# An mLSTM gate job folded into an o block, and that block visited tokens-first at a seam between two stages

## The chip, the cores and the metric

The kernel runs on one NeuronCore of a Trainium2 chip, as one program. The metric is the device time of one execution in microseconds (us). Five engines work side by side, each through its own list of instructions in order: TensorE (PE in the profile; its weight loads are PEld), VectorE (DVE), ScalarE (ACT), GpSimd (POOL) and SyncE (SP, which here only issues transfers). They wait for each other through semaphores.

## The reference

Two transformer blocks run one after the other on 256 tokens of width 2048, in float32. The first block ends in an expert layer (each token draws 16 rows of a table for each of 8 heads; with two groups of 128 tokens that is 256 gathers of one row for each token of a group). The second block begins with an RMS norm and one wide projection, whose columns are split:

```python
h = rms_norm_2(x, mix_norm_g[l])
p = h @ w_in[l]
(lru_x, lru_z, ml_u, ml_o, ml_z, ml_i, ml_f,
 mo_q, mo_k, mo_v, mo_z) = jnp.split(p, SPLIT_POINTS, axis=-1)
...
ig = (ig_pre.astype(jnp.float32) + bi).transpose(0, 2, 1)          # ml_i, 4 columns
lf = jax.nn.log_sigmoid(fg_pre.astype(jnp.float32) + bf)...        # ml_f, 4 columns
h = jax.nn.sigmoid(o.astype(jnp.float32))... * h                   # ml_o, 768 columns
return (hn.reshape(B, T, ML_W) * jax.nn.silu(z...))                # ml_z, 768 columns
```

## The kernel before

**Projections.** A projection is a stream of weight chunks (class `Stream`). A chunk is two 128-row slices of a weight block (`DEEP = 2`), so a block over the 2048 inputs is 8 chunks. Chunks go round 8 slots of the buffer `ring`. For each chunk SP loads the raw weights, ACT writes their rounded part (`act.activation(high(c), raw(c), ACT.Copy)`, L497), DVE the remainder (L519), and PE multiplies three times for each slice and group: high by high, high by low, low by high. In a "feat" job the weights are the stationary operand and 256 tokens stream (L551); in a "tok" job a group of 128 tokens is stationary, in two groups, and the weight columns stream (L554). A slot is free for its next load when PE has visited its chunk for all groups. ACT copies finished blocks out of the PSUM banks (`take_out`, L445), five chunks behind its own splitting.

**Ticks.** Work that runs beside the stream (`Beside`: the mix norm, LRU, mLSTM, attention) is written as generators that yield ticks. Two chunks make a tick. ACT and DVE do the work of a tick 6 chunks ahead of PE's count (`AHEAD = 3` ticks).

**Order of jobs in the second block.** `gates` is a feat job of 72 padded columns with `deep=8`, so 2 chunks; it holds ml_i and ml_f. Then `lru` (2 blocks of 512 columns, 16 chunks), `ml_u` (2 of 384), `ml_oz` (tok, 3 blocks of 512 columns, 24 chunks: o and z), `mo_v`, `mo`, `out2`, and the memory attention. PE turns the gates from features to tokens by two transposes in tick 2.

**The seam.** In the expert layer (`peer`) a gather by POOL brings one row for each of 128 tokens, 1 MB of "down" and 1 MB of "up" in all; 16 gathers are a unit (one head, one token group), and the gathers are called rows here, numbered 0 to 255; DVE takes the dot product with the down half (L2071), ACT makes a weight and a diagonal (L1741 to L1749), PE adds the up half through the diagonal into banks 0 to 3 (L1644). Tokens 0-127 are finished by unit 8 of 16, and their part of the next norm (`hi` and `lo`, the halves that the projection reads) is nearly done when the last units run. Row `END` = 254 is added by L1655, and row 255 by DVE (L2086), straight into the residual of tokens 128-255, four pieces of 512 columns. From there the norm of tokens 128-255 is a chain: ACT squares each piece (L1845), DVE sums (L2090, L2091), ACT takes the root (L1848), DVE inverts (L2093), both scale the rows (L1852, L2097), PE turns them (L599), ACT and DVE take them out as high and low (L603, L607), eight 128x128 pieces at a time. Before the change PE fills its wait with 46 transposes whose result nobody reads (`stay_busy`, L1661), and the first chunk of the projection waits until half of the lows are there: `stream.chunks[n].needs = [(low, KC // 2 * (n + 1))]`.

SP starts the first four chunk loads after row 254 and all up parts of the last two rows have landed, and the next four when the banks are read out (`ended`). It then writes the residual to DRAM (`residual_away`, 2 MB) when the rows are turned.

## Time and profile before

| | |
|---|---|
| runs | 2249.84, 2250.82, 2250.99 us (median 2250.82) |
| profiled execution | 2249.5 us, its span 2247.6 us |
| PE busy | 2041.4 us (91% of the span) |
| DVE busy / ACT busy | 1291.3 us / 818.3 us |
| span up to the seam | 1752 us |
| span of the second block | 1752 to 2247.6 us |

Times in rows are in us from the start of the span. "Busy" counts an engine's instructions and not its waits. A matmul row's length is longer than its share of the pipe, since matmuls overlap: the pace of PE is read from the distance of starts.

### The profile page before, as it was taken

Reading aid. Unit: us, or ns where it says so; the run is one execution under the profiler, and the core shown is the slowest. Engines: PE = TensorE matmul, PEld = TensorE weight load, DVE = VectorE, ACT = ScalarE, POOL = GpSimd, SP = SyncE. Lnnn points to the kernel's source line nnn. Section 1 sums busy time; section 2 is a strip of 40 time slices with the busy share of each in tenths; the row PEclk is TensorE's granted clock in tenths of the full one; section 3 lists DMA queues with packets and bytes.
Section 4 is the critical chain, followed back from the end, with each engine's and each line's share of the span. In section 5 each row is a group of like instructions: output and inputs, shape, how many; then the busy total and the mean of one; then the engine's idle time right before and its main releaser. Section 6 shows DMA issues by size and latency. Waiting matters only on the chain.

```text
span 2247.6 us, 21949 instructions
## 1 busy us (share of the span) xinstructions
PE 2041.4 (91%) x8197; PEld 1335.4 (59%) x8197; DVE 1291.3 (57%) x2056; ACT 818.3 (36%) x1783; POOL 277.8 (12%) x271
## 2 busy tenths in 40 slices
PE   8999999999889889977788898899877999999998
PEld 6888888755444444432233344444332898999887
DVE  6555565655554554654665564565564766475555
ACT  6455565412212212212222221222331655355555
POOL 0000000021222222111121112212112100000000
PEclk9999999999999999999999999999999999999999
DMA  7555566699999999999999999999999756467653
GB/s 249 158 163 165 168 200 234 247 404 425 427 427 427 428 426 426 428 425 428 428 407 428 428 428 427 427 425 427 427 422 426 272 159 180 126 192 209 189 178 121
DMA packets 90778, 729.51 MB, mean 325 GB/s; under 512 B 10512, under 2 KB 11536, under 8 KB 53680
## 3 DMA queue, kind: packets, MB, share of 16 engines
q0 software_dynamic: 37440, 536.89, 56.5%
q1 hardware_dynamic: 53232, 191.23, 26.4%
q8 instruction: 64, 1.05, 0.2%
q14 instruction: 42, 0.34, 0.0%
HBM read 723.89 MB, written 4.19 MB: 324 GB/s over the span
## 4 chain that ended last, share of the span: by engine, by line
PE 53%; DMA 30%; DVE 10%; issue 3%; ACT 3%; POOL 0%; DVEq 0%; POOLq 0%; SPq 0%; ACTq 0%
DMA ring<-in_peer_rows_dram,work 30%; PE bank L554 25%; PE bank L1644 13%; PE bank L551 9%; DVE ring L2071 7%; PE bank L1606 1%; ACT work L1749 1%; ACT work L1742 1%; ACT work L1741 0%; PE bank L1193 0%; PE bank L1217 0%; PE bank L1557 0%; DVE ring_r L519 0%; DVE act_r L778 0%; DVE work L1956 0%
## 5 line engine op out<-in xcount | busy, mean ns | idle before, releaser
L1644 PE MATMUL bank<-ring,work 128*128 128x512 f32 x2032 | 953.7, 613 | 185.2 <-ACT work L1749 182.3
L1644 PEld LDWEIGHTS bank<-ring,work 128*128 128x128 f32 x2032 | 373.2, 193 | 678.4 <-issue 379.3
L519 DVE TENSOR_TENSOR ring_r<-ring,ring_r 128x1024 fp32r<-128x1024 f32 (+2 forms) x300 | 335.5, 1145 | 289.5 <-ACT ring_r L497 289.1
L2071 DVE CUSTOM_DVE_ANT_1 ring<-ring,mix_t 128x2048 f32<-128x2048 f32 x128 | 293.4, 2292 | 291.5 <-DMA ring<-in_peer_rows_dram,work 291.3
L2071 DVE CUSTOM_DVE_ANT_0 ring<-ring,mix_t 128x2048 f32<-128x2048 f32 x128 | 293.4, 2292 | 264.8 <-DMA ring<-in_peer_rows_dram,work 264.5
L1882 POOL DMA_INDIRECT ring<-in_peer_rows_dram,work x254 | 264.0, 1039 | 1464.3 <-PE bank L1644 928.9
L1741 ACT ACTIVATE work<-work 128x1 f32<-128x1 f32 x256 | 51.9, 203 | 973.2 <-DVE work L2071 973.1
L554 PE MATMUL bank<-ring_r,mix_r 128*128 128x512 f32 (+1 forms) x1152 | 364.5, 392 | 0.0
L497 ACT ACTIVATE ring_r<-ring 128x1024 fp32r<-128x1024 f32 (+2 forms) x300 | 289.3, 995 | 166.8 <-DMA ring<-in_w_out_dram 52.0
L554 PE MATMUL bank<-ring_r,act_r 128*128 128x512 f32 (+1 forms) x768 | 268.7, 384 | 0.0
L554 PEld LDWEIGHTS bank<-ring_r,mix_r 128*128 128x128 f32 x1152 | 214.4, 188 | 43.0 <-issue 1.8
L551 PE MATMUL bank<-act_r,ring_r 128*128 128x256 f32 (+1 forms) x1136 | 217.0, 286 | 2.1 <-DVE mix_r L607 2.1
L551 PEld LDWEIGHTS bank<-act_r,ring_r 128*128 128x128 f32 (+1 forms) x1136 | 179.7, 191 | 3.2 <-DVE mix_r L607 2.3
L551 PE MATMUL bank<-mix_r,ring_r 128*128 128x256 f32 (+1 forms) x688 | 179.9, 285 | 1.9 <-DVE ring_r L519 1.9
L554 PEld LDWEIGHTS bank<-ring_r,act_r 128*128 128x128 f32 x768 | 142.9, 188 | 25.5
L1606 PEld LDWEIGHTS bank<-act_t,h 128*128 128x128 f32 x512 | 96.8, 190 | 62.0 <-issue 53.8
L1606 PE MATMUL bank<-act_t,h 128*128 128x256 f32 x512 | 129.9, 379 | 0.7 <-DVE x_res L1903 0.7
L551 PEld LDWEIGHTS bank<-mix_r,ring_r 128*128 128x128 f32 (+1 forms) x688 | 125.1, 189 | 2.5 <-DVE act_r L778 2.3
L1749 ACT ACTIVATE work<-const,work 128x128 f32<-128x128 f32 x255 | 102.4, 401 | 8.3
L554 PE MATMUL bank<-ring_r,h_r 128*128 128x512 f32 x288 | 83.3, 394 | 0.0
L1742 ACT ACTIVATE work<-work 128x1 f32<-128x1 f32 x256 | 75.4, 295 | 8.3
L554 PEld LDWEIGHTS bank<-ring_r,h_r 128*128 128x128 f32 x288 | 53.9, 188 | 11.4
(438 smaller groups left out, 1344.4 us busy)
## 6 DMA issues: line engine op xcount, KB each, us to landing
ring<-in_w_in_dil_dram SPq DMA_DIRECT2D x72, 512.0 KB, 3.5
ring<-in_w_out_dram SPq DMA_DIRECT2D x64, 512.0 KB, 3.6
ring<-in_w_in_mo_dram SPq DMA_DIRECT2D x48, 384.0 KB, 3.3
h<-in_w_query_dram SPq DMA_DIRECT2D x14, 1024.0 KB, 12.2
ring<-in_w_in_gla_dram SPq DMA_DIRECT2D x24, 512.0 KB, 3.6
ring<-in_w_in_ml_oz_dram SPq DMA_DIRECT2D x24, 512.0 KB, 3.6
h<-in_xa_wkv_dram SPq DMA_DIRECT2D x8, 1024.0 KB, 22.0
ring<-in_w_in_lru_dram SPq DMA_DIRECT2D x16, 512.0 KB, 5.5
```

The costliest lines, as they stand in the source:

```text
L497: act.activation(high(c), raw(c), ACT.Copy).then_inc(k.weights_high, 1)
L519: dve.tensor_tensor(low(c), raw(c), plain(high(c)), ALU.subtract).then_inc(k.weights_low, 1)
L551: m = pe.matmul(bank[0:job.m, 0:T], w[:, q, g * job.m:(g + 1) * job.m], a[:, q, :], start=start, stop=stop)
L554: m = pe.matmul(bank[:, 0:job.cols], a[:, q, g * P:(g + 1) * P], w[:, q, :], start=start, stop=stop)
L1606: m = pe.matmul(bank[:, f * T:(f + 1) * T], a, w, start=kc == 0, stop=kc == KC - 1)
L1644: m = pe.matmul(B[c][:, :], diag[:, d % 2, :], slots[:, slot_of(d), 1, c * 512:(c + 1) * 512], start=first, stop=last)
L1741: step(act.activation(gelu[:, p, j:j + 1], dots[:, p, j:j + 1], ACT.Gelu_apprx_tanh))
L1742: weighed = act.activation(coef[:, p, j:j + 1], gelu[:, p, j:j + 1], ACT.Copy, scale=gates[:, p, j:j + 1])
L1749: act.activation(diag[:, d % 2, :], k.c("ident"), ACT.Copy, scale=coef[:, p, j:j + 1]).then_inc(diag_ready, 1)
L1882: pool.indirect_dma_start(slots[:, slot_of(d), :, :].rearrange("p a b -> p (a b)"), None, ins["peer_rows"], bass.IndirectOffsetOnAxis(ap=r ...
L2071: dve.tensor_tensor_reduce(row, row, xn[t], 1.0, 0.0, ALU.mult, ALU.add, dots[:, p, j:j + 1]) \
```

## The change

- The gates' 8 columns become columns 384 to 391 of a first o block. The job `gates` is now a tok job of one block, 392 columns, 8 chunks; `ml_oz` has 3 blocks of 384 columns instead of 512. The gates leave the bank by an ACT copy of 8 columns, and the two transposes of them are gone.
- `FRONT`: PE visits chunks 0 to 7 for tokens 0-127, then chunks 0 to 7 for tokens 128-255. The mix norm's turns stand after the sixth of these 16 visits (`TURNS_AT = 3`).
- `EARLY = 3`: chunks 0 to 2 are split into high and low inside the tail of the expert layer. Chunks 0 and 1 are loaded when row 252 is added, 2 and 3 when row 253 is added, 4 to 7 after `ended`.
- `TAKES`: ACT and DVE take the turned rows out before chunk 8 and before chunk 9.
- `stay_busy` is removed. `lag` = 3 ticks keeps the jobs behind the front at the ticks they had.

```diff
+EARLY = 3
+FRONT = tuple((n, t) for t in range(NT) for n in range(SLOTS))
+TURNS_AT = 3
+TAKES = ((8, range(8)), (9, range(8, KC)))
...
     def visits(self):
-        order = [(c, range(c.job.groups)) for c in self.chunks[:len(self.chunks) - self.apart]]
+        first, last = len(self.front) // NT, len(self.chunks) - self.apart
+        order = [(self.chunks[n], (t,), i / NT) for i, (n, t) in enumerate(self.front)]
+        order += [(self.chunks[n], range(self.chunks[n].job.groups), n) for n in range(first, last)]
...
+    def tick(self, p):
+
+        return p / PER_TICK - self.lag
...
-            for need in c.needs:
+            for need in c.needs if 0 in groups else c.late_needs:
                 pe.wait_ge(*need)
...
 def mix_norm_beside(k, norm, beside, stream, away, spilled, clear, name="norm_mix"):
     def scalar(act):
-        for half in range(2):
-            yield -AHEAD + 0.5 * (half + 1)
-            for kc in range(8 * half, 8 * half + 8):
+        for place, kcs in TAKES:
+            yield stream.tick(place) - AHEAD
+            for kc in kcs:
...
     def tensor(pe):
-        yield 0
+        yield stream.tick(TURNS_AT)
...
-    for n in range(2):
-        stream.chunks[n].needs = [(low, KC // 2 * (n + 1))]
+    stream.chunks[0].needs = [(norm.acc_out, NT * 4 - 3)]
+    stream.chunks[1].needs = [(norm.acc_out, NT * 4 - 2)]
+    for n in range(SLOTS):
+        stream.chunks[n].late_needs = [(low, DEEP * (n + 1))]
...
 def peer(...):  # sync
+        sp.wait_ge(added, END - 1)
+        for p in range(2):
+            upcoming.load(sp, p)
+        sp.wait_ge(added, END)
+        for p in range(2, SLOTS // 2):
+            upcoming.load(sp, p)
         for i in range(DEPTH):
             sp.wait_ge(row_in[i], 16 * (UNITS * K // DEPTH))
         for i in range(4):
             sp.wait_ge(up_in[i], 16)
-        sp.wait_ge(added, END)
-        upcoming.start(sp, SLOTS // 2)
         sp.wait_ge(ended, 4)
...
-        def stay_busy():
-            pe.wait_ge(first_lows, 1)
-            for _ in range(IDLE_TURNS):
-                pe.transpose(norm.turned_at(0), k.x3[:, 0, 0:P], k.c("ident"))
...
         k.load_sqrt(act)
+        act.wait_ge(added, END)
+        upcoming.split_high(act, 0)
         for c in range(4):
+            if c == 2:
+                upcoming.split_high(act, 1)
             act.wait_ge(acc_out, 5 + c)
...
+        upcoming.split_high(act, 2)
         act.wait_ge(tail_meaned, 1)
...
         for kc in range(4, 12):
-            m = norm.take_low(dve, 0, kc)
-        m.then_inc(first_lows, 1)
+            norm.take_low(dve, 0, kc)
+        upcoming.split_low(dve, 0)
         dve.wait_ge(last_coef, 1)
         for c in range(4):
+            if c == 2:
+                upcoming.split_low(dve, 1)
...
+        upcoming.split_low(dve, 2)
         dve.wait_ge(tail_rooted, 1)
...
-    gates = Job(ins["w_in_ml_gates"], "feat", lambda b, g: mem.gates_t, from_mix, m=GATE_M, keep=8, deep=KC // 2)
+    gates = Job(ins["w_in_ml_gates"], "tok", lambda b, g: mem.oz[:, g, 0:384], from_mix)
+    gates.beside_cols = lambda g: mem.gates[:, g, :]
...
-    ml_oz = Job(ins["w_in_ml_oz"], "tok", lambda b, g: mem.oz[:, g, b * 512:(b + 1) * 512], from_mix)
+    ml_oz = Job(ins["w_in_ml_oz"], "tok", lambda b, g: mem.oz[:, g, (b + 1) * 384:(b + 2) * 384], from_mix)
```

The lists below are each engine's instructions in program order, with what they wait for in brackets. Some semaphores are given back and used again, and then print under their first name: in PE's rows of the new kernel `norm1_x_turned` is the mix norm's `low`, and in the old kernel `norm1_x_high` is. `weights_low` is DVE's split of a chunk. `ring_r_49` is the rounded weights, `act_r_50` the norm's high half, `mix_r_51` its low half.

PE at the seam, before, from the last matmul of row 254 to the first of the projection:

```order
L1655 MATMUL bank3<-ring,work 128x512
L1661 MATMUL bank4<-const,x_res 128x128 [waits peer_first_lows]
L1661 MATMUL bank4<-const,x_res 128x128 x45
L599 MATMUL bank4<-const,h 128x128 [waits norm_scaled_act,norm_scaled_dve,first_cleared]
L599 MATMUL bank4<-const,h 128x128 x3
L599 MATMUL bank5<-const,h 128x128 x4
L599 MATMUL bank6<-const,h 128x128 [waits norm_scaled_act,norm_scaled_dve]
L599 MATMUL bank6<-const,h 128x128 x3
L599 MATMUL bank7<-const,h 128x128 x4
L551 MATMUL bank0<-act_r_50,ring_r_49 72x256 [waits group_added,weights_low,norm1_x_high]
```

PE at the same place in the changed kernel (bank 0 is tokens 0-127, bank 1 tokens 128-255; a visit is six of these matmuls):

```order
L1689 MATMUL bank3<-ring,work 128x512
L576 MATMUL bank0<-ring_r_49,act_r_50 128x392 [waits weights_low,group_added,peer_acc_out,first_cleared]
...
L576 MATMUL bank0<-ring_r_49,act_r_50 128x392 [waits weights_low,peer_acc_out]
...
L576 MATMUL bank0<-ring_r_49,act_r_50 128x392 [waits weights_low]
...
L621 MATMUL bank4<-const,h 128x128 [waits norm_scaled_act,norm_scaled_dve]
...
L621 MATMUL bank7<-const,h 128x128 x4
L576 MATMUL bank0<-ring_r_49,act_r_50 128x392 [waits weights_low]
...
L576 MATMUL bank1<-ring_r_49,act_r_50 128x392 [waits group_added,weights_low,norm1_x_turned]
```

The 46 idle transposes are gone, six visits stand ahead of the turns and two behind them, and eight visits for tokens 128-255 follow, each with a wait of its own for the lows.

ACT from its table load at the end of the expert layer, before:

```order
L219 ACT_TABLE_LOAD
L219 ACTIVATE sums<-const 128x1
L1845 ACTIVATE h,sums<-x_res 128x512 [waits peer_acc_out] x4
L1848 ACTIVATE sums<-sums 128x1 [waits peer_tail_meaned]
L1852 ACTIVATE h<-x_res,sums 128x512 [waits peer_tail_inverted]
L1852 ACTIVATE h<-x_res,sums 128x512
L497 ACTIVATE ring_r_49<-ring 128x576 [waits slot0_loaded,first_cleared]
L603 ACTIVATE act_r_50<-bank4,const 128x128 [waits norm1_const_in] x2
```

and in the changed kernel:

```order
L219 ACT_TABLE_LOAD
L219 ACTIVATE sums<-const 128x1
L373 ACTIVATE ring_r_49<-ring 128x784 [waits slot0_loaded,peer_added]
L1877 ACTIVATE h,sums<-x_res 128x512 [waits peer_acc_out] x2
L373 ACTIVATE ring_r_49<-ring 128x784 [waits slot1_loaded]
L1877 ACTIVATE h,sums<-x_res 128x512 [waits peer_acc_out] x2
L373 ACTIVATE ring_r_49<-ring 128x784 [waits slot2_loaded]
L1881 ACTIVATE sums<-sums 128x1 [waits peer_tail_meaned]
L1885 ACTIVATE h<-x_res,sums 128x512 [waits peer_tail_inverted]
L1885 ACTIVATE h<-x_res,sums 128x512
L373 ACTIVATE ring_r_49<-ring 128x784 [waits slot3_loaded,first_cleared]
```

Three splits of 784 columns now stand between the steps of the norm's chain; DVE has its three counterparts at the same steps.

ACT a little later in the changed kernel, where the turned rows are taken out (slot 0 here is its second use, by chunk 8):

```order
L373 ACTIVATE ring_r_49<-ring 128x784 [waits slot7_loaded]
L625 ACTIVATE act_r_50<-bank4,const 128x128 [waits norm1_ident_in] x2
...
L625 ACTIVATE act_r_50<-bank7,const 128x128 [waits norm1_ident_in] x2
L373 ACTIVATE ring_r_49<-ring 128x1024 [waits slot0_loaded]
L625 ACTIVATE act_r_50<-bank4,const 128x128 [waits norm1_x_turned,norm1_ident_in] x2
```

The split of chunk 8 stands between the two halves of the takes; in the old kernel the split of chunk 1 stood there.

## Rows read from the trace of the kernel before

**Rows 1.** Stretches: length, busy PE, PEld, DVE, ACT, POOL; clock, DMA share, GB/s.

```profile
1761.30:1768.50 7.20, 7.15 (x48) 7.15 (x49) 7.20 (x13) 5.54 (x11) 0.00 (x0) 0.76 1.04 407
1850.00:1884.00 34.00, 34.00 (x187) 29.53 (x186) 24.93 (x47) 19.62 (x33) 0.00 (x0) 1.00 0.67 200
```

**Rows 2.** Waits of PE from 1755 us on, first row: total, times, longest.

```profile
PE bank L551 <- DVE mix_r L607: 2.1, 1, 2.1
```

**Rows 3.** Timeline of PE in an `ml_oz` block, then a `mo_v` block.

```profile
1861.71 0.39 PE L554 MATMUL bank<-ring_r,mix_r 128*128 128x512 f32 x1
1862.39 0.39 PE L554 MATMUL bank<-ring_r,mix_r 128*128 128x512 f32 x1
...
1937.48 0.33 PE L554 MATMUL bank<-ring_r,mix_r 128*128 128x384 f32 x1
1938.00 0.33 PE L554 MATMUL bank<-ring_r,mix_r 128*128 128x384 f32 x1
```

**Rows 4.** Timeline of the seam, all engines.

```profile
1740.13 3.70 PE L1644 MATMUL bank<-ring,work 128*128 128x512 f32 x8 [1.20 <-ACT work L1749]
...
1746.60 2.29 DVE L2071 CUSTOM_DVE_ANT_0 ring<-ring,mix_t 128x2048 f32<-128x2048 f32 x1 [0.18 <-DMA ring<-in_peer_rows_dram,work]
...
1748.94 2.16 DVE L607 SCALAR_TENSOR_TENSOR mix_r<-bank,const,act_r 128x128 fp32r<-128x128 f32 x8
...
1749.48 1.28 ACT L219 ACT_TABLE_LOAD   x1
...
1751.59 1.41 DVE L2086 SCALAR_TENSOR_TENSOR x_res<-ring,work,bank 128x512 f32<-128x512 f32 x2 [0.49 <-issue]
...
1752.37 0.63 ACT L1845 ACTIVATE h<-x_res 128x512 f32<-128x512 f32 x1 [1.39 <-DVE x_res L2086]
...
1753.45 1.40 DVE L2086 SCALAR_TENSOR_TENSOR x_res<-ring,work,bank 128x512 f32<-128x512 f32 x2 [0.46 <-DMA ring<-in_peer_rows_dram,work]
...
1756.46 1.34 ACT L1852 ACTIVATE h<-x_res,sums 128x512 f32<-128x512 f32 x2 [0.23 <-DVE sums L2093]
...
1757.33 1.94 PE L599 MATMUL bank<-const,h 128*128 128x128 f32 x16
...
1761.35 0.68 PE L551 MATMUL bank<-act_r,ring_r 128*72 128x256 f32 x2 [2.09 <-DVE mix_r L607]
...
1768.58 0.40 PE L551 MATMUL bank<-act_r,ring_r 128*128 128x256 f32 x2
```

**Rows 5.** Groups by form, 1752 to 2100 us: splits and takes.

```profile
L519 DVE TENSOR_TENSOR ring_r<-ring,ring_r 128x768 fp32r<-128x768 f32 x80 | 74.2, 955 | 86.1 <-ACT ring_r L497 85.9
L497 ACT ACTIVATE ring_r<-ring 128x768 fp32r<-128x768 f32 x80 | 64.9, 840 | 52.6 <-DMA ring<-in_w_in_mo_dram 25.7 <-DMA ring<-in_w_in_mo_v_dram 16.8 <-DMA ring<-in_w_in_ml_u_dram 10.1
L519 DVE TENSOR_TENSOR ring_r<-ring,ring_r 128x1024 fp32r<-128x1024 f32 x49 | 57.9, 1221 | 28.2 <-ACT ring_r L497 28.2
L497 ACT ACTIVATE ring_r<-ring 128x1024 fp32r<-128x1024 f32 x49 | 50.0, 1062 | 19.9 <-DMA ring<-in_w_in_ml_oz_dram 14.9 <-DMA ring<-in_w_in_lru_dram 4.2 <-DMA ring<-in_w_out_dram 0.6
```

**Rows 6.** The 512 KB loads of `ml_oz`, from issue to landing.

```profile
DMA to landing us min/median/max: 3.4/3.6/5.0
```

**Rows 7.** A 2 MB weight load among the row fetches: SP, then DVE.

```profile
1434.16 0.80 SPq L1447 DMA_DIRECT2D h<-in_xa_wkv_dram  x2
...
1436.02 2.29 DVE L2071 CUSTOM_DVE_ANT_0 ring<-ring,mix_t 128x2048 f32<-128x2048 f32 x1 [2.61 <-DMA ring<-in_peer_rows_dram,work]
...
1442.47 2.29 DVE L2071 CUSTOM_DVE_ANT_0 ring<-ring,mix_t 128x2048 f32<-128x2048 f32 x1 [4.15 <-DMA ring<-in_peer_rows_dram,work]
...
1449.84 2.29 DVE L2071 CUSTOM_DVE_ANT_0 ring<-ring,mix_t 128x2048 f32<-128x2048 f32 x1 [5.07 <-DMA ring<-in_peer_rows_dram,work]
```

**Rows 8.** PE in the same stretch, and the granted clock around it.

```profile
1445.82 3.70 PE L1644 MATMUL bank<-ring,work 128*128 128x512 f32 x8 [1.82 <-ACT work L1749]
...
1453.19 5.40 PE L1644 MATMUL bank<-ring,work 128*128 128x512 f32 x8 [2.81 <-ACT work L1749]
...
1455.00:1457.00 2.00, 2.00 (x4) 0.96 (x3) 1.35 (x1) 0.00 (x0) 0.00 (x0) 0.50 0.98 418
```

More of the change, by code:

```diff
@@ L274, in __init__ @@
         self.apart = False
-        self.needs = []
+        self.needs, self.late_needs = [], []
 class Stream:
-    def __init__(self, k, order, first_slot, banks=range(8), late_banks=None, apart=0, runs=None):
+    def __init__(self, k, order, first_slot, banks=range(8), late_banks=None, apart=0, runs=None, front=(), early=0, lag=0):
         self.k, self.chunks, self.taken, self.started = k, [], {}, 0
+        self.front, self.early, self.lag = front, early, lag
         open_blocks, turn = {}, 0
@@ L358, in load, with parts, split_high, split_low @@
         self.started = p + 1
+    def parts(self, p):
+        c = self.chunks[p]
+        n = c.job.deep * c.job.cols
+        return self.k.pieces[:, c.slot, 0:n], self.k.pieces_r[:, SLOTS + c.slot, 0:n], self.k.pieces_r[:, c.slot, 0:n]
+    def split_high(self, act, p):
+        raw, high, low = self.parts(p)
+        act.wait_ge(*self.chunks[p].loaded)
+        act.activation(high, raw, ACT.Copy).then_inc(self.k.weights_high, 1)
+    def split_low(self, dve, p):
+        raw, high, low = self.parts(p)
+        dve.wait_ge(self.k.weights_high, self.chunks[p].n + 1)
+        dve.tensor_tensor(low, raw, high.bitcast(F32), ALU.subtract).then_inc(self.k.weights_low, 1)
     def start(self, sp, count=SLOTS):
@@ L442, in take_out @@
             else:
[L443 removed]
+                cols = job.cols
+                if job.beside_cols is not None:
+                    dst = job.beside_cols(g)
+                    cols -= dst.shape[-1]
+                    eng.activation(dst, k.banks[i][:, cols:job.cols], ACT.Copy)
+                src = k.banks[i][0:job.keep, 0:T] if job.kind == "feat" else k.banks[i][:, 0:cols]
                 scale = 1.0 if job.scale is None else job.scale[:, g:g + 1]
@@ L458, in at_tick @@
     def at_tick(at, p):
-        at(p / PER_TICK)
+        at(stream.tick(p))
     def sync(sp):
@@ L467, in sync @@
                 stream.load(sp, p)
-        rest(len(chunks) // PER_TICK - AHEAD)
+        rest(stream.tick(len(chunks)) - AHEAD)
         if upcoming is not None:
@@ L493, in scalar @@
             if p < len(chunks):
-                c = chunks[p]
-                act.wait_ge(*c.loaded)
-                act.activation(high(c), raw(c), ACT.Copy).then_inc(k.weights_high, 1)
+                if p >= stream.early:
+                    stream.split_high(act, p)
             for n in parts_at(p)[1:]:
                 split_high(act, n)
-        rest(len(chunks) // PER_TICK)
+        rest(stream.tick(len(chunks)))
         if follow is not None:
@@ L515, in vector @@
             if p < len(chunks):
-                c = chunks[p]
-                dve.wait_ge(k.weights_high, c.n + 1)
-                dve.tensor_tensor(low(c), raw(c), plain(high(c)), ALU.subtract).then_inc(k.weights_low, 1)
+                if p >= stream.early:
+                    stream.split_low(dve, p)
             for n in parts_at(p)[1:]:
                 split_low(dve, n)
-        rest(len(chunks) // PER_TICK)
+        rest(stream.tick(len(chunks)))
         if follow is not None:
@@ L559, in tensor @@
                         m.then_inc(k.slot_used, 1)
-        rest(len(stream.visits()) // PER_TICK)
+        rest(stream.tick(len(chunks)))
         if follow is not None and follow.tensor is not None:
@@ L634, in vector @@
     def vector(dve):
-        for half in range(2):
-            yield -AHEAD + 0.5 * (half + 1)
-            for kc in range(8 * half, 8 * half + 8):
+        for place, kcs in TAKES:
+            yield stream.tick(place) - AHEAD
+            for kc in kcs:
                 dve.wait_ge(high, kc // 2 * 2 + 2)
@@ L2144, in __init__ @@
         self.eights = [area.take(8) for _ in range(3)]
-        self.gates_t = area.take(T, parts=8)
+        self.gates = shaped(area.take(T)[:, 0:NT * 8], NT, 8)
         self.bd = area.take(3, MLC, P)
@@ L3040, in memory_beside @@
     first = stream.at(mem_q, 0)
-    at = lambda n: (first + n) / PER_TICK
+    at = lambda n: stream.tick(first + n)
     x_hi, x_lo = shaped(k.mix_r[:, :], KC, T), shaped(k.act_r[:, :], KC, T)
```

43 lines of the change are left out of this document (17 added, 26 removed).

## The prediction, written before the changed kernel was run

> **What bounds the kernel now.** I read the stretches first. From 1761.3 us PE is busy in nearly the whole of every stretch, 34.00 of 34.00 us in the one where `ml_oz` runs, at full granted clock [rows 1], and the longest wait in PE's list from there to the end is the 2.1 us in front of the first projection matmul [rows 2]. So the second block is a row of PE work without gaps, and a microsecond of matmuls taken out of it is a microsecond of the kernel, and one put in costs the same. The seam is bound by something else: in the timeline the last dot product starts at 1746.60, the last two pieces of the residual wait for a transfer until 1753.45, the rows are scaled from 1756.46, turned from 1757.33, and PE starts the projection at 1761.35 [rows 4]. That is a chain through DVE and ACT. The change touches both: it shortens the PE row, and it puts PE work and more DVE and ACT work into the chain.
>
> **Columns taken out.** In an `ml_oz` block the starts of matmuls three apart are 0.68 us apart at 512 columns; in `mo_v` they are 0.52 us apart at 384 [rows 3]. That is 0.227 and 0.173 us each, 0.0533 less. `ml_oz` has 24 chunks of 12 matmuls, 288 in all: 15.4 us less. The two transposes of the gates go too (16 such took 1.94 us [rows 4]): 0.2 us less.
>
> **Columns put in.** The new block has 96 matmuls of 392 columns. At the same slope that is 0.177 us each, 1.06 us for a visit of six, 17.0 us for 16 visits. The old gates took 7.2 us, from 1761.35 to the first LRU matmul at about 1768.5 [rows 4], at a granted clock of 0.76 [rows 1], so 5.5 us of them were work. The whole change is -15.6 us plus the delay of that first LRU matmul. I work out this delay.
>
> **Rows arrive later.** Two loads of 0.4 MB now start when row 252 is added, at 1743.8 [rows 4], while the down part of row 255 is still under way (its dot product waits for it until 1746.60). Where a 2 MB load was issued at 1434.16 among row fetches, the dot products, which come every 4.9 us otherwise (a fetch of 2.1 MB at 426 GB/s [rows 8]), were 6.45 us apart, so 1.55 us late after 8.3 us: the load took a fifth of the transfer time; the next was 7.37 us behind, a third [rows 7]. A fifth to a third of 2.7 us is 0.5 to 0.9 us; I take 0.7. Bounds: 0, and 1.9 us (all 0.8 MB ahead of the row at 426 GB/s). The Trainium skill (DMA: Bandwidth & Descriptors, "SWDGE vs HWDGE vs iDMA") says that each engine goes round robin between its software and hardware queues; with even shares the row would be the full 1.9 us late and the sum 1.2 us higher. The trace shows a smaller share, so I stay with 0.7.
>
> **The tail with three splits in it.** A split of 784 columns takes ACT 0.83 us and DVE 0.95 us, by the means at 768 columns, 64.9/80 and 74.2/80 [rows 5]. With the dot product 0.7 late, DVE's eight lows (2.16 us) end at 1751.8; ACT has its table and its small root at 1751.7, splits chunk 0 until 1752.5, DVE until 1753.6, so the first piece of the residual starts at 1753.65 instead of 1751.59. Two pieces end at 1755.05. The square of a piece starts 0.78 us after the piece (1752.37 after 1751.59) and takes 0.73 with its read-out, so ACT is free at 1755.9, splits chunk 1 until 1756.7, DVE until 1757.8; the third piece starts there instead of 1753.45. Its late transfer, 0.46 us of wait before, is covered even if the loads hold it up 2 us. From third piece to scaling it was 3.0 us (1753.45 to 1756.46); chunk 2's splits add about 1.35 us, since DVE's stands before its reciprocal: scaling at 1762.15 instead of 1756.46 [rows 4]. ACT scales 1.3 us and then splits chunk 3 (1764.3), DVE too (1765.3). Chunks 4 to 7 follow at DVE's 0.95 us: 1766.3, 1767.2, 1768.2, 1769.1.
>
> **PE in the front.** Visits 0 to 2 run singly at about 1754.5, 1757.9 and 1762.0, and cost nothing, since nobody waits for them. From visit 3 (1765.4) PE has work. Its clock will be down: behind a wait of 2.1 us the clock was 0.76 over the next 7.2 us, which cost 1.7 us [rows 1, 4]; behind one of 2.8 us eight matmuls took 5.40 us instead of 3.70, at a clock of 0.50 in one stretch [rows 8], again 1.7 us. I charge 1.7 us (bounds 0 and, if it stays low, the third rival). Visits 3 to 5: 1765.4 + 3.2 + 1.7 = 1770.3. Turns (1.94 us): 1772.2. Visits 6 and 7: 1774.4. Call this X.
>
> **A wait between the halves.** The visits for tokens 128-255 begin at X; the first four need the first eight takes, done at about 1773.5. The fifth needs take 9 and 10, and those stand on ACT and DVE behind the split of chunk 8 (the last listing). Chunk 8 goes into slot 0, which is free when chunk 0 has had its second visit: X + 1.06. Then the load (3.6 us [rows 6]), ACT's split (1.02), DVE's (1.18) [rows 5], two takes (0.6) and some 0.35 us of handovers: X + 7.8. PE arrives at X + 4.2 and waits 3.6 us. Bounds by the shortest and longest landing, 3.4 and 5.0 us: a wait of 3.4 to 5.0. Behind that wait the clock falls again: 1.7 us, by the same rows. Queued behind PE's wait are only its own visits; queued behind ACT's wait for chunk 8 are the other eight takes. The block ends at X + 7.8 + 4.2 + 1.7 = 1788.1, against 1768.5: **19.6 us late**.
>
> **What I cost at nothing.** Bank 0 and 1 must be copied out before the third and fourth group of the first LRU chunk; ACT does it behind its splits of chunks 9 to 11, at about X + 11.5 to 12.5, just ahead of PE. The 2 MB write of the residual and the LRU tables are issued behind chunk 11's load; 4.2 MB at 407 GB/s [rows 1] are through some 10 us later, and chunk 12 is wanted only 11 us after the block's end. If either cover fails, it costs about a microsecond. In `ml_oz` DVE was busy 24.93 of 34 us [rows 1]; the same 11 chunks will take about 27 us and 22 us of DVE, 82%. I count no wait there.
>
> **The sum.** 19.6 - 15.6 = +4.0 us. The profiled execution took 2249.5 us (span 2247.6), 1.3 under the median of the three runs; it would be 2253.5, and the median 2254.8. A measurement of this kernel tells about 0.2% (4.5 us) from no change, so this is just inside no change.
>
> **Rivals.** (1) *The new work fits the wait after all.* If the clock stays up both times and the rows are not held up, 4.1 us go and the sum is -0.1. If besides the split of chunk 8 is not what the takes wait for, it is -3.7 us, and with a chain a little shorter than mine faster by over 0.2%. For it: after a wait of 1.82 us the clock held, eight matmuls taking 3.70 us [rows 8]. Against: the lists show the split of chunk 8 between the takes, and waits of 2.1 and 2.8 us both brought the clock down. Chance 0.22, of which 0.10 is faster. (2) *The shorter `ml_oz` chunks are not all gained*: the mLSTM chain on ACT and DVE is bound to ticks, a tick falls from 5.4 to 4.2 us, and from the point where a tick's DVE and ACT work (split included) is longer than that, PE waits. Price 0.3 to 0.6 us in each of 12 ticks: +8 to +11 us in all, slower. For it DVE's 82%; against it, `mo_v` chunks of 384 columns show no wait of PE [rows 2]. Chance 0.15. (3) *The clock stays low through the block*, PE being fed in pieces: visits 3 to 7 take 1.96 us each (392 columns at 1.2 GHz), the turns 3.9, the later visits 0.9 more each: about 10 us more, +14. The Trainium skill (TensorE: Matmul & The Clock Gate, "HAM oscillation") describes it: a matmul stream cut by waits falls to the low clock at each of them. The trace agrees as far as each of two waits brought one fall, but each time the clock came back while PE worked without a gap, and from visit 3 on it does. Chance 0.08.
>
> **Chances.** Forecast (a late chain, one wait of 3 to 5 us, two falls of the clock): 0.55, own range +1 to +7 us; about a third of it (0.19) lies above 4.5. Slower by over 0.2%: 0.19 + 0.15 + 0.08 = 0.42. Faster: 0.10. Within 0.2%: 0.36 + 0.12 = 0.48. The range leaves out the third rival, the top of the second and the far end of the first: 2247.5 to 2261.5.
>
> **What would show it.** Right: scaling of the rows 5 to 6 us later than before on DVE and ACT; PE's first visit of tokens 128-255 some 22 us after the last add; a wait of 3 to 5 us before the fifth of these, released by DVE's take; a clock near 0.5 in two places; the first LRU matmul about 20 us later; `ml_oz` at 2.08 us a chunk. Wrong: the first LRU matmul less than 15 us late (the sum turns negative), or waits of PE between `ml_oz` chunks.

## The result, and the profile after

| | before | after |
|---|---|---|
| time of the runs | 2250.92 us (2248.72 to 2252.83, 20 runs) | 2254.15 us (2251.84 to 2258.66, 20 runs) |
| ratio to before | | 1.0013, interval 1.0007 to 1.0019 |
| span of the profiled execution | 2247.6 us | 2251.4 us |

The change costs 3.2 us, 0.13%: it lies inside what was called no change, and 0.65 us from the forecast of 2254.8. Everything ahead of the seam is the same code in both kernels, and yet row 253's dot product starts at 1741.67 us in the one profile and at 1742.54 in the other (in the experiments up to 1747.51). So I measure all kernels from that dot product, the third from the last: first to the first matmul of the LRU projection, then from there to the end of the span. These two and their sum are the columns of the table of experiments.

PE's waits from 1755 to 1860 us in the changed kernel (total, times, longest), where before had one of 2.1 [rows 2]:

```profile
PE bank L576 <- DVE ring_r L379: 5.2, 3, 2.3
PE bank L576 <- DVE mix_r L629: 3.5, 1, 3.5
```

Up to the end the list has only three more, of 1.4, 0.5 and 0.3 us, none in `ml_oz`. PE's timeline shows where these stand; only rows with a wait, the turns and the first LRU matmul are shown (beside [rows 4]):

```profile
1751.82 1.98 PE L1689 MATMUL bank<-ring,work 128*128 128x512 f32 x4 [0.51 <-DMA ring<-in_peer_rows_dram,work]
1754.41 0.59 PE L576 MATMUL bank<-ring_r,act_r 128*128 128x392 f32 x2 [0.61 <-DVE x_res L2121]
1757.62 0.59 PE L576 MATMUL bank<-ring_r,act_r 128*128 128x392 f32 x2 [1.91 <-DVE ring_r L379]
1761.36 1.02 PE L576 MATMUL bank<-ring_r,act_r 128*128 128x392 f32 x2 [2.30 <-DVE ring_r L379]
1764.62 1.02 PE L576 MATMUL bank<-ring_r,act_r 128*128 128x392 f32 x2 [0.94 <-DVE ring_r L379]
...
1769.87 1.91 PE L621 MATMUL bank<-const,h 128*128 128x128 f32 x16
...
1781.69 0.62 PE L576 MATMUL bank<-ring_r,act_r 128*128 128x392 f32 x2 [3.50 <-DVE mix_r L629]
...
1787.62 0.40 PE L573 MATMUL bank<-act_r,ring_r 128*128 128x256 f32 x2
```

Then DVE and ACT at the same place: the last dot product, the splits that stand between the steps of the norm, the scaling, and the wait for chunk 8's load.

```profile
1747.52 2.29 DVE L2104 CUSTOM_DVE_ANT_0 ring<-ring,mix_t 128x2048 f32<-128x2048 f32 x1 [0.23 <-DMA ring<-in_peer_rows_dram,work]
...
1753.57 1.40 DVE L2121 SCALAR_TENSOR_TENSOR x_res<-ring,work,bank 128x512 f32<-128x512 f32 x2
1756.50 0.97 DVE L379 TENSOR_TENSOR ring_r<-ring,ring_r 128x784 fp32r<-128x784 f32 x1 [1.53 <-ACT ring_r L373]
1757.39 1.40 DVE L2121 SCALAR_TENSOR_TENSOR x_res<-ring,work,bank 128x512 f32<-128x512 f32 x2
...
1761.41 1.33 ACT L1885 ACTIVATE h<-x_res,sums 128x512 f32<-128x512 f32 x2 [1.02 <-DVE sums L2129]
...
1778.81 1.06 ACT L373 ACTIVATE ring_r<-ring 128x1024 fp32r<-128x1024 f32 x1 [6.13 <-DMA ring<-in_w_in_lru_dram]
```

And stretches (length, busy PE, PEld, DVE, ACT, POOL; clock, DMA share, GB/s):

```profile
1760.00:1768.00 8.00, 5.71 (x16) 5.19 (x17) 6.34 (x9) 5.45 (x9) 0.00 (x0) 0.50 0.34 127
1768.00:1770.00 2.00, 2.00 (x11) 1.97 (x11) 0.11 (x1) 0.00 (x0) 0.00 (x0) 0.78 0.00 0
1770.00:1781.00 11.00, 8.20 (x53) 7.87 (x51) 3.27 (x9) 4.37 (x14) 0.00 (x0) 1.00 0.44 119
...
1784.00:1786.00 2.00, 2.00 (x7) 2.00 (x7) 2.00 (x3) 1.50 (x3) 0.00 (x0) 0.51 0.97 414
...
1876.00:1910.00 34.00, 34.00 (x199) 33.69 (x198) 27.33 (x50) 20.50 (x37) 0.00 (x0) 1.00 0.62 181
```

The reader is to see three things. The clock is at its low level (0.50, 1.2 GHz) in 1760 to 1768 and again behind the 3.50 us wait. Between 1768 and 1770 no byte moves, and the same holds of all of 1765 to 1776: SP is waiting for a slot. And in `ml_oz` (last row) PE is busy all of 34 us while DVE is busy 27.33.

From row 253's dot to the first LRU matmul it now takes 45.08 us instead of 26.91 (+18.17), and from there to the end 463.78 instead of 479.02 (-15.24): +2.93 us.

### The profile page after: what moved, and what is told of

Read it like the earlier page. It is cut to its first block, busy times and chain, and to the rows that moved or that the text cites. A ratio compares the mean times of both kernels' runs of the same rounds, so it can differ in the third digit from the quotient of the medians.

```text
span 2251.4 us, 21980 instructions
## 1 busy us (share of the span) xinstructions
PE 2033.7 (90%) x8197; PEld 1338.8 (59%) x8197; DVE 1290.4 (57%) x2062; ACT 817.6 (36%) x1792; POOL 285.7 (13%) x271
## 4 chain that ended last, share of the span: by engine, by line
PE 51%; DMA 32%; DVE 9%; ACT 3%; issue 3%; DVEq 0%; POOLq 0%; SPq 0%; ACTq 0%
DMA ring<-in_peer_rows_dram,work 31%; PE bank L576 24%; PE bank L1678 13%; PE bank L573 9%; DVE ring L2104 7%; PE bank L1640 1%; ACT work L1777 1%; ACT work L1770 1%; ACT work L1769 1%; DMA ring<-in_w_in_gla_dram 0%; DVE ring_r L379 0%; PE bank L1223 0%; PE bank L1247 0%; ACT ring_r L373 0%; PE bank L1591 0%
## 5 line engine op out<-in xcount | busy, mean ns | idle before, releaser
L379 DVE TENSOR_TENSOR ring_r<-ring,ring_r 128x1024 fp32r<-128x1024 f32 (+3 forms) x306 | 335.0, 1121 | 292.7 <-ACT ring_r L373 292.1
L1915 POOL DMA_INDIRECT ring<-in_peer_rows_dram,work x254 | 271.9, 1071 | 1457.2 <-PE bank L1678 924.3
L576 PE MATMUL bank<-ring_r,mix_r 128*128 128x512 f32 (+2 forms) x1184 | 371.9, 388 | 0.0
L373 ACT ACTIVATE ring_r<-ring 128x1024 fp32r<-128x1024 f32 (+3 forms) x306 | 288.9, 975 | 176.4 <-DMA ring<-in_w_out_dram 53.9
L576 PE MATMUL bank<-ring_r,act_r 128*128 128x512 f32 (+2 forms) x832 | 278.7, 373 | 9.3 <-DVE ring_r L379 5.2
L576 PEld LDWEIGHTS bank<-ring_r,mix_r 128*128 128x128 f32 x1184 | 221.8, 189 | 39.2 <-issue 1.8
L573 PE MATMUL bank<-act_r,ring_r 128*128 128x256 f32 (+1 forms) x1104 | 209.8, 285 | 0.0
L573 PE MATMUL bank<-mix_r,ring_r 128*128 128x256 f32 (+1 forms) x672 | 174.8, 284 | 1.7 <-DVE ring_r L379 1.7
L573 PEld LDWEIGHTS bank<-act_r,ring_r 128*128 128x128 f32 (+1 forms) x1104 | 174.4, 190 | 0.9 <-issue 0.5
L576 PEld LDWEIGHTS bank<-ring_r,act_r 128*128 128x128 f32 x832 | 155.7, 191 | 29.9 <-DVE ring_r L379 4.2
## 6 DMA issues: line engine op xcount, KB each, us to landing
h<-in_w_query_dram SPq DMA_DIRECT2D x14, 1024.0 KB, 12.4
```

The costliest lines, as they stand in the source:

```text
L373: act.activation(high, raw, ACT.Copy).then_inc(self.k.weights_high, 1)
L379: dve.tensor_tensor(low, raw, high.bitcast(F32), ALU.subtract).then_inc(self.k.weights_low, 1)
L573: m = pe.matmul(bank[0:job.m, 0:T], w[:, q, g * job.m:(g + 1) * job.m], a[:, q, :], start=start, stop=stop)
L576: m = pe.matmul(bank[:, 0:job.cols], a[:, q, g * P:(g + 1) * P], w[:, q, :], start=start, stop=stop)
L1915: pool.indirect_dma_start(slots[:, slot_of(d), :, :].rearrange("p a b -> p (a b)"), None, ins["peer_rows"], bass.IndirectOffsetOnAxis(ap=r ...
```

## The experiments

Twelve more kernels were timed. "Dot to LRU" and "LRU to end" are from one profiled execution of each. The seven kernels with the narrow `ml_oz` and no wait of PE in the LRU's first blocks agree in "LRU to end" within 0.6 us (463.78 to 464.33). The norm's chain scatters as much: with the same tail and late loads the scaling starts 14.79 us behind the dot in before, and 15.23 to 15.38 in f4, e2 and g3. So single profiles tell about 0.6 us apart. The times tell less, since most of their intervals are some 4 us wide. Against before, each sum lies within the interval of its ratio, but for f2 (+4.73 us by the sum, 0.0021).

| kernel | ratio to before, interval | dot to LRU | LRU to end | sum |
|---|---|---|---|---|
| before | | 26.91 | 479.02 | 505.93 |
| after | 1.0013, 1.0007 to 1.0019 | 45.08 | 463.78 | 508.86 |
| e1 takes together | 1.0011, 1.0002 to 1.0019 | 40.10 | 468.42 | 508.52 |
| e2 columns alone | 0.9991, 0.9983 to 1.0000 | 39.35 | 464.33 | 503.68 |
| e3 no early splits | 1.0019, 1.0009 to 1.0029 | 46.10 | 463.85 | 509.95 |
| e4 idle turns | 1.0001, 0.9992 to 1.0009 | 41.56 | 463.86 | 505.42 |
| f1 bank 0 early | 1.0014, 1.0005 to 1.0022 | 40.14 | 468.01 | 508.15 |
| f2 loads late | 1.0010, 1.0002 to 1.0019 | 46.78 | 463.88 | 510.66 |
| f3 bank 0 early, idle turns | 1.0003, 0.9995 to 1.0012 | 37.86 | 467.85 | 505.71 |
| f4 columns, fine needs | 0.9983, 0.9974 to 0.9991 | 37.32 | 464.02 | 501.34 |
| g1 both banks early | 1.0016, 1.0007 to 1.0025 | 40.31 | 469.22 | 509.53 |
| g2 both banks, idle turns | 1.0008, 0.9999 to 1.0017 | 37.82 | 469.47 | 507.29 |
| g3 before, fine needs | 0.9988, 0.9979 to 0.9997 | 24.25 | 479.84 | 504.09 |
| h1 write first | 0.9983, 0.9974 to 0.9992 | 37.84 | 463.85 | 501.69 |

### The parts of the change

**e1.** Both halves of the takes ahead of the split of chunk 8.

```diff
-TAKES = ((8, range(8)), (9, range(8, KC)))
+TAKES = ((8, range(8)), (8, range(8, KC)))
```

> The changed kernel with one edit: both halves of the takes stand ahead of the split of chunk 8, on ACT and on DVE. Theory A (PE's 3.5 us wait before the fifth visit of tokens 128-255 comes from the split of chunk 8 standing between the takes, and brings the second fall of the clock): the wait is gone, the clock stays up behind it, 3.5 + 1.7 = 5.2 us less than the changed kernel, so about 2249.0 us. Theory B (the wait only moves, since chunk 8 itself is not ready sooner and PE would wait in front of it): the wait reappears before the first LRU chunk, and the time stays within 1.5 us of the changed kernel.

The 3.5 us wait is gone, with the fall of the clock behind it, and the LRU starts 5.0 us earlier. But the total moves only 0.3 us, as theory B had it, though the new wait stands inside the first LRU chunk and not ahead of it. PE now waits 2.71 us at the LRU's third group for a bank that ACT has not copied out, and ACT stands behind its splits, whose loads are late. The timeline of both engines:

```profile
1786.41 1.06 ACT L373 ACTIVATE ring_r<-ring 128x1024 fp32r<-128x1024 f32 x1 [0.54 <-DMA ring<-in_w_in_lru_dram]
...
1787.43 0.48 ACT L471 ACTIVATE h<-bank 128x384 f32<-128x384 f32 x1
...
1787.96 0.50 PE L573 MATMUL bank<-act_r,ring_r 128*128 128x256 f32 x2 [2.71 <-ACT h L471]
```

So the wait between the halves was real, and a second one lay behind it.

**e2.** The columns of the change with the order, loads, splits, takes and idle transposes of before.

```diff
-FRONT = tuple((n, t) for t in range(NT) for n in range(SLOTS))
-TURNS_AT = 3
-TAKES = ((8, range(8)), (9, range(8, KC)))
+FRONT = ()
+TURNS_AT = 0
+TAKES = ((1, range(8)), (2, range(8, KC)))
...
+        stream.chunks[n].needs = [(low, KC // 2 * (n // 4 + 1))]
```

> The columns alone: gates in the o block as in the changed kernel, but each chunk visited once for both token groups, no splits and no loads inside the tail, the idle transposes back, takes around the split of chunk 1 as before. Theory A (columns saved are PE time saved, and the order of the front is what loses it): first LRU matmul about 11 us later than in the kernel before instead of 18 to 19, ml_oz 15.4 us shorter, so 4.4 us less than before (2246.5) and about 7.6 less than the changed kernel. Theory B (the saving in ml_oz is partly given back by waits there, and the new front is worth its cost): within 1 us of the kernel before or above the changed kernel.

2.25 us less than before by the profiles, ratio 0.9991 with 1.0000 as the end of its interval: half of what I expected. The LRU starts 12.4 us later, not 11, and from there to the end 14.7 us are gained, not 15.4. The waits are 0.69 us ahead of the turns (for ACT's scaling) and 2.48 us behind them (for the takes), where before had one of 2.09. By PE's timeline, rows with a wait:

```profile
1759.41 0.85 PE L621 MATMUL bank<-const,h 128*128 128x128 f32 x6 [0.69 <-ACT h L1881]
...
1763.83 0.63 PE L576 MATMUL bank<-ring_r,act_r 128*128 128x392 f32 x2 [2.48 <-DVE mix_r L629]
```

The part of the change that gains is the columns. The rest of it, which is the order by halves, the early loads and splits, and the idle transposes left out, loses 5.2 us against it (508.86 - 503.68).

**e3.** No early splits; the loads stay early.

```diff
-EARLY = 3
+EARLY = 0
```

(and the six calls of `split_high` and `split_low` in the tail are gone.)

> The changed kernel without the three splits in the tail of the expert layer: the tokens-first visits stay, chunks 0 to 7 are all split behind the scaling of the rows. Theory A (the late chain costs little, because PE was bound from the fourth visit on by DVE's pace of splits and then by its own low clock): scaling 5 us earlier, visits 0 to 5 run at one go from about 3 us after it, turns about 1 us earlier than in the changed kernel, so 1 us less (2253). Theory B (the splits in the chain delay the turns one for one): 4 to 5 us less.

A miss of both theories: 1.1 us more than after, and not 1 or 4 to 5 less. The scaling comes 17.02 us behind the dot, where before took 14.79 and after 18.87. Even with no split in the tail it is 2.2 us late, and DVE's rows show why (the pieces of the residual, which need the last up row):

```profile
1756.08 1.41 DVE L2113 SCALAR_TENSOR_TENSOR x_res<-ring,work,bank 128x512 f32<-128x512 f32 x2 [1.39 <-issue]
1759.27 1.40 DVE L2113 SCALAR_TENSOR_TENSOR x_res<-ring,work,bank 128x512 f32<-128x512 f32 x2 [1.78 <-DMA ring<-in_peer_rows_dram,work]
```

Of the 4.1 us by which the scaling is late in the changed kernel, the splits as such add 1.9 to what the loads cause; in exchange they have three visits done early.

**f2.** e3 with the loads where the kernel before has them.

```diff
-        sp.wait_ge(added, END - 1)
-        for p in range(2):
-            upcoming.load(sp, p)
-        sp.wait_ge(added, END)
-        for p in range(2, SLOTS // 2):
-            upcoming.load(sp, p)
         for i in range(DEPTH):
...
             sp.wait_ge(up_in[i], 16)
+        sp.wait_ge(added, END)
+        upcoming.start(sp, SLOTS // 2)
```

> This is the version without the early splits, with the weight loads issued where the kernel before issued them, behind the up parts of the last row. Theory A, what delays the scaling of tokens 128-255 is that the first weight loads share the DMA engines with the last up parts: the scaling starts 14.8 us behind row 253's dot as in the kernel before, not 17.0, and VectorE's residual adds have no wait of over 1 us between them. Theory B, it is the order of ScalarE's and VectorE's work: the scaling stays at 16.5 to 17.5. For the time either way: chunk 0 lands later, so the first visit stays near 20 us behind the dot, and the time changes by less than 1 us against the version with early loads, ratio to the kernel before 1.001 to 1.002.

The scaling is at 15.51: 1.5 of the 2.2 us go with the loads, 0.7 stay. Most of these 0.7 are the scatter of this chain and not a cost of the change: g3, e2 and f4, whose loads are late too, have it at 15.23 to 15.38, and DVE's wait for the last up row, 0.46 us in before, is 0.88 in e2, 1.17 in g3 and 1.28 here. So theory A holds for the scaling within that scatter, but not its bound of 1 us on that wait. The sum is 0.7 us longer than e3's and the ratio to before lower (1.0010 against 1.0019), so on the total nothing can be told.

### The clock

**e4.** After, with transposes that nobody reads in three of PE's waits.

```diff
+    def fill(pe):
+        for i, n in enumerate((16, 20, 18)):
+            yield stream.tick((i + 1) / NT)
+            for _ in range(n):
+                pe.transpose(norm.turned_at(0), k.x3[:, 0, 0:P], k.c("ident"))
```

> The changed kernel with 16, 20 and 18 idle transposes on PE ahead of the second, third and fourth front visit, about as long as the waits that stand there. Theory A (the clock falls because PE waits between single visits): the granted clock stays at its upper level through the visits for tokens 0-127, which are 1.7 us shorter; the second fall, behind the 3.5 us wait, remains; 1.7 us less than the changed kernel (2252.4). Theory B (what PE does in these gaps doesn't decide the clock, or DVE's splits are the bound there anyway): within 0.5 us of the changed kernel.

3.4 us less in this profile, twice what I expected, because both falls are gone: the stretches that had 0.50 and 0.51 in after have

```profile
1760.00:1768.00 8.00, 7.76 (x55) 7.29 (x53) 6.22 (x11) 5.77 (x9) 0.00 (x0) 1.00 0.46 173
...
1784.00:1786.00 2.00, 2.00 (x18) 2.00 (x17) 0.95 (x1) 0.69 (x3) 0.00 (x0) 1.00 0.98 418
```

although the wait between the halves is still there (3.48 us). From the dot to the turns e4 is 1.95 us shorter than after, and from the turns to the LRU 1.57: the prices of the two falls, 1.7 on average. That the first fall goes with the idle transposes comes back in f3, g2 and h1, whose fronts have it no more. That the second one goes with them isn't shown: it is one execution, and in e3 a wait of 3.43 us at the same place was followed by 0.50, although PE had worked for 16 us ahead of it without a wait.

**f3** is f1 (below) with the same transposes.

> The version with both takes together and bank 0 taken out early, with 16, 20 and 18 idle transposes ahead of visits 2, 3 and 4. If each fall of TensorE's clock costs what the two versions with and without the idle transposes showed (3.5 us for two falls, about 1.7 each), this one, which has one fall left in the block and none at the bank, is 1.7 to 2 us below the version without them: row 253's dot to the end 502.0 us, time about 2247, ratio to the kernel before 0.998. Rival: the idle transposes take as much as the clock gives back, and the two are within 0.7 us of one another.

2.4 us less than f1 by the sums, by the ratio 1.0003 against 1.0014. The clock in the front gives back 2.3 us up to the turns, a little more than in e4, and not the rival's nothing. The total I expected (502.0) was missed since the bank wait is still there, 2.5 us with a clock of 0.57 behind it.

### Where the gain goes

**f1.** ACT copies bank 0 out ahead of its split of chunk 8, on top of e1. (The lines by which `take_out` copies only the groups it is given are left out.)

```diff
+            if stream.front and p == SLOTS:
+                take_out(act, chunks[SLOTS - 1], (0,))
             for c in taken_at(p):
                 if not c.job.add and not c.job.taken_beside:
-                    take_out(act, c)
+                    take_out(act, c, (1,))
```

> This is the version with both takes of the residual ahead of chunk 8, and ScalarE's take-out of bank 0 moved ahead of the split of chunk 8 (that of bank 1 stays behind the split of chunk 11). Theory A, the 2.7 us wait of the LRU projection's third group for bank 0 comes only from where ScalarE issues that take-out: the wait is gone, the clock behind it stays up, and from row 253's dot to the end it takes 503.9 us where the version before took 508.5 (-4.6) and the kernel before 505.9; time about 2249, ratio to the kernel before 0.999. Theory B, TensorE is held there anyway by the late loads of chunks 8 to 11, beside the 2 MB residual write: the wait is renamed (to a split of chunk 8 or later), at least 2 us of it stay, and the time is 2252 to 2254.

0.4 us less. The wait moves from the third group to the fourth, from bank 0 to bank 1, and is 2.3 us instead of 2.7. Neither theory holds: the wait isn't renamed to a split, but it stays.

**g1.** Bank 1 too, ahead of the split of chunk 10.

```diff
-            if stream.front and p == SLOTS:
-                take_out(act, chunks[SLOTS - 1], (0,))
+            if stream.front and p in (SLOTS, SLOTS + 2):
+                take_out(act, chunks[SLOTS - 1], (p // 2 % 4,))
...
-                    take_out(act, c, (1,))
+                    take_out(act, c, ())
```

> As the version with bank 0 taken out early, with bank 1 taken out ahead of the split of chunk 10, not behind that of chunk 11. That run showed the wait moved from the LRU's third group (bank 0, 2.7 us) to its fourth (bank 1, 2.3 us). Theory A, ScalarE's place for the take-outs is all of it: the o block ends near 1783.5, bank 1 is out 0.6 us later, no wait is left there, the clock stays at 1.00 behind the block, and row 253's dot to the end falls from 508.15 to 504.5 us (2.3 of wait and 1.3 to 1.8 of slow clock); ratio to the kernel before 0.999. Theory B, the late loads of chunks 8 to 11 are the next bound: TensorE then waits 1 us or more for the split of chunk 9 or 10 and less than 1.5 us are gained.

No wait at the banks, and a clock of 1.00 behind the block, as theory A had it. But the total goes up, to 509.53: two other waits begin 12 and 25 us behind the LRU's start (1781.78), by PE's timeline:

```profile
1794.82 0.50 PE L577 MATMUL bank<-act_r,ring_r 128*128 128x256 f32 x2 [1.36 <-DVE ring_r L379]
1808.60 0.47 PE L577 MATMUL bank<-act_r,ring_r 128*128 128x256 f32 x2 [2.01 <-ACT h L473]
```

**g2** is g1 with the idle transposes as well.

> The same with the 16, 20 and 18 idle transposes ahead of visits 2, 3 and 4. By theory A 505.7 less 2.5 of wait and 1.3 to 1.8 of clock: 501.5 to 502 us from row 253's dot to the end, ratio to the kernel before 0.998, level with the version that changes only the columns and waits finely (501.3). By theory B at most 1.5 us are gained and it stays above 504.

The same two waits, 0.69 and 2.88 us, and 507.29. Here the chain can be read. SP's queue (start, time, transfers issued):

```profile
1772.21 3.47 SPq L360 DMA_DIRECT2D ring<-in_w_in_lru_dram  x4
1775.73 0.43 SPq L655 DMA_DIRECT2D residual_away<-x_res  x1
...
1780.23 17.95 SPq L360 DMA_DIRECT2D ring<-in_w_in_lru_dram  x10
```

and ACT's rows behind it:

```profile
1789.42 1.06 ACT L373 ACTIVATE ring_r<-ring 128x1024 fp32r<-128x1024 f32 x1 [6.94 <-DMA ring<-in_w_in_lru_dram]
...
1804.30 0.21 ACT L2706 ACTIVATE work<-work 128x8 f32<-128x8 f32 x1 [3.90 <-DVE work L2411]
```

Chunk 12's load stands behind four loads of 0.5 MB, the 2 MB write of the residual and 0.6 MB of tables. It was issued at 1780.23 and lands at 1789.4. So DVE's split of it is late, and so is the mLSTM's side work that stands behind it in DVE's list; ACT waits 3.90 us for that work (L2411), and ACT's copies of the LRU's first banks, behind this in its list, hold PE. And just ahead of all this nothing is moved at all (last columns: clock, DMA share, GB/s):

```profile
1768.00:1772.00 4.00, 4.00 (x28) 4.00 (x27) 3.69 (x15) 4.00 (x18) 0.00 (x0) 1.00 0.00 0
```

The order by halves frees the first slot only when the block is half done, and SP waits for it.

**h1.** g2 with the write issued as soon as the residual is whole.

```diff
-        yield 0
-        sp.wait_ge(turned, 4)
+        yield -2
+        sp.wait_ge(norm.acc_out, NT * 4)
         sp.dma_start(away, k.x[:, :]).then_inc(spilled, 16)
```

> As the version with both banks taken out early and the idle transposes, with the 2 MB write of the residual issued on SyncE's queue as soon as the residual is whole, ahead of the load of chunk 8; before, it stands behind the load of chunk 11 and ahead of that of chunk 12, when the 16 DMA engines are already full. The transfers of 1765 to 1772 are nearly nothing in that version, so there is room. Theory A, the order by token halves frees the weight slots about 8 us later, all loads from chunk 8 on stand in one queue with the 2 MB, and the splits of chunk 12 and the side work behind them on VectorE are late (the waits of 0.7 and 2.9 us in the LRU's blocks): with the write out of the way chunk 12 lands at least 3 us earlier, both waits go, the LRU projection to the end takes 464 us and not 469.5, and from row 253's dot to the end 502 us, ratio to the kernel before 0.998. Theory B, the write now delays the loads of chunks 4 to 7 or 8, or what is late is VectorE's and ScalarE's side work whatever the loads do: a wait of 2 us or more stays in the LRU's first block, and 505 us or more.

Both waits of PE are gone, LRU to end is 463.85, the sum 501.69, ratio 0.9983. PE's waits from 1748 to 1860 us are now

```profile
PE bank L580 <- DVE x_res L2132: 0.7, 1, 0.7
PE bank L1700 <- DMA ring<-in_peer_rows_dram,work: 0.5, 1, 0.5
PE bank L580 <- DVE ring_r L379: 0.4, 2, 0.3
```

and the split of chunk 12 starts 1786.91 - 1743.81 = 43.1 us behind the dot, where in g2 it was 1789.42 - 1741.61 = 47.8. The side work for which ACT waits (L2706) starts at 1800.91, 57.1 us behind the dot and not 62.7. Theory A holds: chunk 12 is 4.7 us earlier and 5.6 us are gained, with the change's order kept. These are about the two waits (0.69 and 2.88 us) and the fall of the clock to 0.50 that g2 had behind the second.

### The other way

**f4.** e2, with each chunk of the first block waiting for its own two k-chunks.

```diff
-        stream.chunks[n].needs = [(low, KC // 2 * (n // 4 + 1))]
+        stream.chunks[n].needs = [(low, DEEP * (n + 1))]
```

> The version that changes only the columns (order, loads and splits as before), with each chunk's visit waiting for its own two k-chunks of the residual's low parts and not for eight of them. Theory A, what is left on the path ahead of the block is the wait for the half of the takes (2.5 and 0.7 us, and the clock that falls behind it): both go, and from row 253's dot to the end it takes 500.5 to 501.5 us where the coarse waits took 503.7; ratio to the kernel before 0.998. Theory B, VectorE's takes are the bound, at about 0.25 us each: TensorE waits as long in small pieces, and the gain is under 1 us.

2.3 us less than e2, 4.6 less than before, ratio 0.9983. The wait of 2.5 us has become one of 0.9 for the takes and one of 0.6 for a split, and the clock is 1.00 throughout. The 0.7 us ahead of the turns, which I had expected to go too, are still there (0.59): they are for ACT's scaling, which no wait for the lows touches.

```profile
1760.06 1.94 PE L621 MATMUL bank<-const,h 128*128 128x128 f32 x16 [0.59 <-ACT h L1881]
1762.93 0.62 PE L576 MATMUL bank<-ring_r,act_r 128*128 128x392 f32 x2 [0.93 <-DVE mix_r L629]
1768.40 0.59 PE L576 MATMUL bank<-ring_r,act_r 128*128 128x392 f32 x2 [0.59 <-DVE ring_r L379]
```

It is level with h1 and simpler: the order of before, other columns and a finer wait.

**g3.** The kernel before with fine waits in the gates' two chunks.

```diff
+                if c.fine is not None:
+                    pe.wait_ge(c.fine[0], c.fine[1] + q + 1)
```

> The kernel before with one edit: the gates' matmuls wait for each k-chunk of the residual's low parts by itself, not for eight at a time. Theory A, the gain of the version with the columns changed and fine waits (4.6 us less than before from row 253's dot to the end) is half the columns and half the fine waits, and the columns don't matter for the second: here it takes 503.5 to 504.3 us where the kernel before took 505.9, ratio 0.999. Theory B, in the kernel before the gates' own 96 short matmuls at the slow clock set the pace: TensorE's first gates matmul starts 1.5 us earlier but the LRU projection no more than 0.7 us earlier, ratio 1.000.

Theory A holds: 1.8 us less than before (ratio 0.9988), the LRU starting 2.7 us earlier, of which 0.8 are lost again behind it. So f4's 4.6 us are about half columns (e2: 2.25) and half fine waits (g3: 1.84, f4 against e2: 2.34).

## Why the prediction was right, step by step

- **Columns taken out and put in.** -15.6 forecast, -15.24 measured from LRU to end. In `ml_oz` three matmuls of 384 columns take 0.52 us by PE's timeline:

```profile
1888.91 0.33 PE L576 MATMUL bank<-ring_r,mix_r 128*128 128x384 f32 x1
1889.43 0.33 PE L576 MATMUL bank<-ring_r,mix_r 128*128 128x384 f32 x1
```

  DVE is busy 80% of the 34 us shown, forecast 82%, and PE doesn't wait there. So the second rival is out.
- **Rows arrive later.** Mis-sized and misplaced. I forecast 0.7 us for the last dot product. It is 4.98 us behind row 253's, before 4.93, and the kernels with late loads have 4.93 to 4.98 as well: no delay can be told. (I wrote 426 GB/s to [rows 8], which show 418; the 1.9 us stay 1.9.) The Trainium skill (DMA: Bandwidth & Descriptors, "SWDGE vs HWDGE vs iDMA") has each engine go round robin between its software and hardware queues. With even shares it would have been 1.9 us, an estimate; the trace does not agree for this row. What the loads delay is an up row: PE waits 0.51 us for one at L1689, and 0.4 to 0.7 us in all nine kernels with early loads, in none of the five with late ones. At the scaling it is 1.5 us (e3 against f2). In the changed kernel the splits cover most of this, as I said they would.
- **The tail with three splits.** The scaling is 4.1 us later, forecast 5.7; 0.65 of the difference is the dot product, and 0.3 us each were too much for the steps to the first piece, from there to the third, and on to the scaling. This term is the one that I mis-sized: the first visit for tokens 128-255 starts 31.2 us behind the dot, forecast 32.7, and from it to the LRU the forecast (13.7 us) is right to 0.2.
- **PE in the front.** Three waits for splits (1.91, 2.30 and 0.94) and one fall of the clock to 0.50, charged at 1.7 us; with the idle transposes the way to the turns is 1.95 to 2.5 us shorter than in the same kernel without them. The Trainium skill (TensorE: Matmul & The Clock Gate, "HAM oscillation") tells of a matmul stream in which each wait brings such a fall. The traces agree in part: a fall stands behind the 3.50 us wait of after and none behind the 3.48 us of e4. So a wait's length alone doesn't decide it. The third rival did not come: the clock is 1.00 from 1770 until the wait between the halves is over.
- **A wait between the halves.** Forecast 3.6 us ahead of the fifth visit, released by DVE's take: 3.50 at 1781.69, at that place, by L629, with a fall of the clock behind it. The cause, the split of chunk 8 between the takes, is shown by e1. The block ends 18.2 us later, forecast 19.6.
- **What I cost at nothing.** In the changed kernel both covers hold, but only since the 3.5 us wait lies ahead of them (e1 and g1 take it away, and they fail). I said a failing cover costs about a microsecond. It is 2.7 us of wait and about 1.9 of clock and other loss behind it in e1 (468.42 - 463.78 = 4.6), and 5.6 us in g2 when the 2 MB write was the cover that failed.
- **The first rival** has its mechanism right and is conditional on more than I named: with the clock up (e4) 505.42 is 0.5 under before; with the split of chunk 8 out of the takes' way as well I gave -3.7 against before, and f3, which has both and bank 0 early, shows -0.2 (e1, with the clock down, +2.6). Only h1, with the clock up and both banks and the write moved too, comes to -4.2.

The sum came out 1.1 us off (+4.0 against +2.93): 1.4 too much in the delay, less 0.4 too much in the gain. That the median came within 0.65 us is in part luck, since these two errors have opposite signs and the intervals are wider than either.

## What to carry to other kernels

Removing a wait is worth its length only if nothing behind it lived on its slack: here a 3.5 us wait went, and the same microseconds came back three times, at a bank, at a split and at side work, until the one queue behind all of them (loads behind a 2 MB write, with idle transfer time just ahead) was cleared. When a new order visits everything twice before it frees a buffer, look first at what is issued when the first buffer comes free. And before reordering, make waits as fine as the data allow (each consumer waits only for the pieces it reads): a finer semaphore wait, and nothing else, gave 1.8 us in the kernel before and 2.3 in the one with the new columns.

## What the runs showed of the hardware

- Neither the length of a wait of PE nor steady work ahead of it told whether the clock would fall. Waits of 1.36 us (g1) and 3.48 us (e4) left the granted clock at 1.00; waits of 1.91 and 3.50 us (after), 2.48 (e2), 2.50 (f3) and 3.43 (e3) were followed by 0.50. PE had worked without a wait for 15 us ahead of e4's and for 16 us ahead of e3's. What decides it stays open here.
- One fall of the clock cost 1.6 to 2.5 us (after against e4, f1 against f3, g1 against g2).
- Loads issued on another queue while row fetches were under way did not measurably delay the last down half, but PE then waited 0.4 to 0.7 us for an up row, and the scaling came 1.5 us later (e3 against f2).
- Row 253's dot product starts between 1741.47 and 1747.51 us in the profiles of kernels that are equal up to there. This spread is larger than most of the effects above, and is why they are measured from a common event.
